# A diffusion-backbone step on one Trainium2 core: expert weights requested in single 1 MB units instead of pairs of 2 MB

## The chip, the cores and the metric

The kernel runs on 1 core of one Trainium2 chip. The metric is the device time of one execution in microseconds (us); several runs are made and their median is given. A profiled execution of the same program gives the trace from which all rows below come.

## What is computed

Two layers work on 384 tokens of width 1024 (128 context tokens, 256 latent tokens), all in float32. Each layer has a modulated attention block with three mixers, then a mixture of 16 experts in which every expert chooses 48 tokens (32 of the latent, 16 of the context tokens). The expert part is what matters here:

```python
def expert_choice_ffn(h, p):
    ...
    aff = jax.nn.softmax((xs @ p['w_router']).astype(jnp.float32), axis=-1)
    gate, idx = lax.top_k(aff.T, cap)
    xe = xs[idx]
    hg = jnp.einsum('ecd,edf->ecf', xe, p['w_gate'])
    hu = jnp.einsum('ecd,edf->ecf', xe, p['w_up'])
    ye = jnp.einsum('ecf,efd->ecd', jax.nn.silu(hg) * hu, p['w_down']) * gate[..., None].astype(h.dtype)
    out = jnp.zeros_like(xs).at[idx.reshape(-1)].add(ye.reshape(-1, d))
```

Each expert has three matrices of 1024 x 1024, 4 MB each, read from HBM once per layer: 16 experts x 12 MB in each of 2 layers.

## The kernel before

**Units and buffers.** All weights are packed on the host into units of 128 partitions x 2048 float32, 1 MB each. An expert has 12 units (4 of each matrix, two blocks of 128 input rows each), a layer has 192 expert units. SBUF holds 18 buffers of one unit: buffers 0 to 7 lie in the tensor `ring`, buffers 8 to 17 in free places of the tensor `arena`; the last ten become free only when the attention block of the layer has finished with what lies there.

**The plan.** `placed` (L277) runs on the host when the program is built. It writes a list `order` of requests: layer, units, buffers, and how often each buffer must have been read before. For every layer the attention units come first, in a ring of eight buffers; then the last vectors of this layer and the first units of the next (`ahead`); then the 192 expert units in turns over the 18 buffers. In layer 0 the first two turns of expert units (36 units), in layer 1 the first 32 units are single requests. From there on the plan of before takes buffers in `pairs`: two buffers that are neighbours in SBUF get two consecutive units in one request of 2 MB. Eight pairs and two single buffers (11 and 12) make one turn. The last 12 units of a layer are single again. `packed_experts` (L381) lays the units of one request out in HBM so that each partition's share of the request is contiguous: 16 KB for a pair, 8 KB for a single.

**The queue.** SyncE (SP) walks `order` (L707) and issues every weight request on one DMA queue, q1, in program order. Ahead of a request it waits until each buffer of it has been read (L720), and the first time in a layer also for what lay in an `arena` buffer:

```python
for i, use in zip(group, taken):
    if use:
        sp.wait_ge(used[i].s, use)
...
i = group[0]
if unit[0] == "expert":
    c0, c1 = unit[1] * P * SLOT, (unit[1] + len(units)) * P * SLOT
    sp.dma_start(span(group), a["w_exp"][l, c0:c1].rearrange("(p n) -> p n", p=P))\
        .then_inc(filled[i].s, 16)
```

The expert requests are L728, those of attention weights L732, of vectors L739. After the fourth unit of layer 1's first projection (`("c0", 3)`) SP waits for the last combine of layer 0 (`comb_mm`) before it asks for the vectors.

**The reader.** TensorE (PE) waits in `arrived` (L1826) for the request that holds a unit, and `wide` (L2475) multiplies it: 4 calls a unit, each two MATMUL rows of the profile, all on L2482. The first three units of a matrix release their buffer (`used`) with their last product; the fourth is put into `owed`, and the next product that goes through `settle` (L1834) releases it. The last unit of a layer is thus released by the first product of the last combine (L2565). In layer 1 the first projection is `project` (L1992, products on L2005), which reads the units c0, 0 to 3.

Of the kernel before, what the change touches and what calls it, by code (L numbers as in the profile page):

```python
# [25 lines left out]
DEPTH = 2  # L26
# [15 lines left out]
RING = 6  # L42
# [234 lines left out]
def placed(extra):  # L277

    place, order, uses, loads, last = {}, [], [0] * (SLOTS + extra), [0] * (SLOTS + extra), {}

    def put(layer, units, slots):

        loads[slots[0]] += 1
        for unit, slot in zip(units, slots):
            place[layer, unit] = slot, slots[0], loads[slots[0]], uses[slot] + 1
        order.append((layer, units, slots, [uses[slot] for slot in slots]))
        for slot in slots:
            uses[slot] += 1
            last[slot] = len(order)

    for layer in range(DEPTH):
        two = sorted(range(0, RING, 2), key=lambda i: min(last.get(i, i - SLOTS), last.get(i + 1, i - SLOTS)))
        ring = [two[0], two[1], two[1] + 1, two[2], two[2] + 1, two[0] + 1] + list(range(RING, SLOTS))
        body = [u for u in PLAN if u[0] != "gain2" and (layer == 0 or u[:2] != ("ada", 0))]
        whole = body.index(("ada", 1, KC - 1))
        turn = [n % SLOTS for n in range(whole)] + [4]
        turn += [(5, 0, 1, 2, 4, 3)[n % RING] for n in range(len(body) - len(turn))]
        for unit, n in zip(body, turn):
            put(layer, [unit], [ring[n]])
        at = [place[layer, u][0] for u in body[-RING:]]  # L300
        ahead = [(layer, ("gain2", u)) for u in range(4)]
        if layer + 1 < DEPTH:
            ahead += [(layer + 1, ("ada", 0, k)) for k in range(KC)]
        experts = [("expert", n) for n in range(ALL_EXP)]
        sooner, later, last_open = [9, 10, 8, 16, 6, 7, 15, 17], at[0:2] + [12, 13], at[2:6] + [14]
        if layer + 1 < DEPTH:
            turn = sooner + [11] + later[0:1] + last_open + later[1:]
        else:
            turn = sooner + [11] + later + last_open
        for slot in (sooner + later if layer + 1 < DEPTH else turn) + turn:  # L310
            of, unit = ahead.pop(0) if ahead else (layer, experts.pop(0))
            put(of, [unit], [slot])
        once_more = turn if layer + 1 < DEPTH else []
        pairs = [sorted(at[n:n + 2]) for n in range(0, RING, 2)] + [[6, 7], [9, 10], [13, 8], [15, 14], [16, 17]]
        assert all(b == a + 1 for a, b in pairs[:4])
        turn = sorted(pairs + [[11], [12]], key=lambda group: max(turn.index(slot) for slot in group))
        for slot in once_more:
            put(layer, [experts.pop(0)], [slot])
        n = 0
        while experts:  # L320
            slots = turn[n % len(turn)]
            n += 1
            for part in [slots] if len(experts) > 12 else [[slot] for slot in slots[:len(experts)]]:
                put(layer, [experts.pop(0) for _ in part], part)
        order.append((layer, None, None, None))
    return place, order

# [53 lines left out]
def packed_experts(w):  # L381

    parts = [w[n].reshape(DEPTH, NE, 4, 2, P, D).transpose(0, 1, 2, 4, 3, 5) for n in ("w_gate", "w_up", "w_down")]
    units = np.stack(parts, 2).reshape(DEPTH, ALL_EXP, P, SLOT)
    out = np.zeros((DEPTH, ALL_EXP, P * SLOT), np.float32)
    for layer, group, _, _ in placed(EXTRAS)[1]:
        if group and group[0][0] == "expert":
            n, m = group[0][1], len(group)
            out[layer, n:n + m] = units[layer, n:n + m].transpose(1, 0, 2).reshape(m, P * SLOT)
    return out.reshape(DEPTH, ALL_EXP * P * SLOT)  # L390
# [41 lines left out]
def backbone(nc, a):  # L432
    ctx = ExitStack()
    with ctx:
# [160 lines left out]
        filled = [sem(f"filled{i}") for i in range(len(slots))]  # L595
        used = [sem(f"used{i}") for i in range(len(slots))]
        place, order = placed(EXTRAS)

        def span(group):
# [2006 lines left out]
```

How the kernel before makes its waits and increments, by code:

```python
        @block.sync  # L693
# [16 lines left out]
                    continue  # L710
                unit = units[0]
                if unit == ("c0", 0) and l == 0:
                    sp.dma_start(CST[:, 0:C_SEL], a["constants"][:, 0:C_SEL]).then_inc(const_in.s, 16)
                    for t in range(1, NT):
                        sp.dma_start(X[:, t], a["x_sample"].rearrange("b (t p) d -> t p (b d)", p=P)[t - 1])\
                            .then_inc(x_in[t].s, 16)
                for i, use in zip(group, taken):
                    if use:
                        sp.wait_ge(used[i].s, use)
                    if i in waiting and (unit[0] in ("expert", "gain2") or of > l):
                        apart(sp)
                        for signal, count in waiting.pop(i):
                            sp.wait_ge(signal.s, signal.at(l, count))
                i = group[0]
                if unit[0] == "expert":
                    c0, c1 = unit[1] * P * SLOT, (unit[1] + len(units)) * P * SLOT
# [2 lines left out]
                else:  # L730
                    w = unit_width(unit)
                    sp.dma_start(slots[i][:, 0:w], w_att[of, UNIT[unit], :, 0:w]).then_inc(filled[i].s, 16)
                    if unit in (("c0", 3), ("c1", 3)):
                        if l and unit[0] == "c0":
                            sp.wait_ge(comb_mm.s, comb_mm.at(l, 0))
                        for name, dst in (("norms", GNS), ("small", VEC), ("cached", CTX)) if unit[0] == "c0" else \
                                (("keyval", UKVS), ("bias", BR)):
```

## Time and profile before

| what | us |
|---|---|
| median of 3 runs | 1883.65 (1882.49 to 1886.97) |
| profiled execution, its own time | 1885.0 |
| its span in the trace | 1883.2 |
| PE busy (93% of the span) | 1751.7 |
| VectorE busy | 682.8 |
| ScalarE busy | 333.3 |
| GpSimd busy | 361.6 |

The span is from the first to the last instruction of the trace. PE's granted clock was 0.989 of full speed in the mean. Queue q1 moved 535.65 MB in the span. Busy shares of the whole span mix stages: attention (about 0 to 440 us and 950 to 1340 us), where the requests come in bursts, and the expert stages (about 500 to 950 us and 1430 to 1870 us), where they form one long stream.

### The profile page before, as it was taken

The page shows a single profiled execution, that of the slowest core. Times are in us where ns is not written, and L with a number is a line of the kernel's source. Part 1 is how long each engine was busy: PE and PEld are TensorE (multiplying, and loading weights), DVE is VectorE, ACT ScalarE, POOL GpSimd, SP SyncE. Part 2 cuts the span into 40 slices and gives each one's busy share as a digit, 9 for nine tenths or more (in the row PEclk, how much of TensorE's full clock was granted, in tenths as well). Part 3 has the DMA queues.
Part 4 walks back from the last instruction along what each step waited for, and adds up shares of the span by engine and source line. Part 5 has one row for each costly group of instructions (what it writes and reads, how often), then busy time and mean ns, then how long its engine had stood idle before and what let it go on. Part 6 is the DMA issues. An engine that isn't in the chain of part 4 may idle for free.

```text
span 1883.2 us, 22029 instructions
## 1 busy us (share of the span) xinstructions
PE 1751.7 (93%) x8734; PEld 984.7 (52%) x8734; DVE 682.8 (36%) x1405; ACT 333.3 (18%) x826; POOL 361.6 (19%) x389
## 2 busy tenths in 40 slices
PE   7999999999998998889899999999999999897886
PEld 5667877784533333233256588788744333332322
DVE  2355547742412212121134564667433121211213
ACT  3232213220301000000022331232112010100101
POOL 0634654320000000000006546624100000000000
PEclk9999999999999999999999999999999999999999
DMA  9255231249699999999960732322548999999996
GB/s 370 110 193 207 96 114 55 81 182 420 233 426 429 430 428 429 430 429 429 425 227 39 291 126 79 130 84 110 235 185 349 430 429 429 429 429 429 429 428 291
DMA packets 59380, 541.18 MB, mean 287 GB/s; under 512 B 7128, under 2 KB 7560, under 8 KB 14480
## 3 DMA queue, kind: packets, MB, share of 16 engines
q1 hardware_dynamic: 57744, 535.65, 68.9%
q0 software_dynamic: 1536, 4.13, 0.6%
q8 instruction: 71, 1.16, 0.2%
q14 instruction: 29, 0.24, 0.0%
HBM read 536.54 MB, written 3.21 MB: 287 GB/s over the span
## 4 chain that ended last, share of the span: by engine, by line
PE 78%; DMA 12%; DVE 4%; SPq 3%; ACT 2%; issue 1%; DVEq 0%; ACTq 0%
PE banks L2482 25%; PE banks L2043 10%; DMA arena<-in_w_exp 7%; PE banks L2095 7%; PE banks L2067 6%; PE banks L2005 5%; PE banks L1852 4%; PE banks L2410 4%; DMA ring<-in_w_exp 4%; SPq L728 3%; PE banks L2565 3%; PE banks L1960 2%; PE banks L2268 2%; PE banks L2209 1%; PE banks L2455 1%; DMA ring<-in_w_att 1%
## 5 line engine op out<-in xcount | busy, mean ns | idle before, releaser
L2482 PE MATMUL banks<-arena 128*64 128x512 f32 x1680 | 379.8, 597 | 26.3 <-DMA arena<-in_w_exp 16.8
L2482 PE MATMUL banks<-ring,arena 128*64 128x512 f32 x1392 | 317.7, 601 | 24.7 <-DMA ring<-in_w_exp 12.2
L2482 PEld LDWEIGHTS banks<-arena 128*64 128x64 f32 x1680 | 117.4, 137 | 269.8 <-issue 220.4
L2482 PEld LDWEIGHTS banks<-ring,arena 128*64 128x64 f32 x1392 | 97.7, 138 | 224.3 <-issue 178.4
L1788 DVE TENSOR_TENSOR arena<-banks,arena 32x512 f32<-32x512 f32 (+1 forms) x128 | 87.9, 687 | 264.8 <-PE banks L2482 263.5
L1852 PE MATMUL banks<-arena 128*128 128x128 f32 (+3 forms) x734 | 106.9, 280 | 26.9 <-DVE arena L1773 18.6
L1852 PEld LDWEIGHTS banks<-arena 128*128 128x128 f32 (+3 forms) x734 | 83.5, 141 | 88.1 <-issue 38.2
L2095 PE MATMUL banks<-arena,ring 128*128 128x384 f32 x384 | 126.8, 488 | 0.0
L859 POOL COPY arena<-arena 128x32 f32<-128x32 f32 x4 | 0.8, 211 | 593.8 <-ACT arena L1126 593.5
L1242 ACT ACTIVATE arena<-banks 128x512 f32<-128x512 f32 x32 | 19.1, 597 | 512.8 <-PE banks L2482 512.8
L2043 PE MATMUL banks<-ring 128*128 128x192 f32 x544 | 96.8, 328 | 1.2 <-DVE arena L1448 1.2
L2095 PEld LDWEIGHTS banks<-arena,ring 128*128 128x128 f32 x384 | 72.1, 190 | 48.9 <-issue 1.5
L1773 DVE TENSOR_TENSOR arena<-arena,banks 128x512 f32<-128x512 f32 x32 | 22.0, 688 | 205.7 <-PE banks L2482 205.7
L2005 PE MATMUL banks<-ring,arena 128*128 128x384 f32 (+1 forms) x288 | 90.9, 474 | 0.7 <-ACT arena L988 0.7
L2043 PEld LDWEIGHTS banks<-ring 128*128 128x128 f32 x544 | 89.0, 190 | 3.2 <-DVE arena L1448 1.6
L964 POOL TENSOR_TENSOR arena<-arena 128x1024 f32<-128x1024 f32 x1 | 2.4, 2367 | 439.8 <-DVE arena L1798 439.8
L2410 PE MATMUL banks<-ring,arena 128*128 128x512 f32 x192 | 85.2, 596 | 1.2 <-DVE arena L1448 1.2
L1770 DVE TENSOR_TENSOR arena<-banks,arena 128x512 f32<-128x512 f32 x32 | 22.1, 691 | 173.3 <-ACT arena L1242 173.3
L1038 ACT ACTIVATE arena<-banks,arena 128x384 f32<-128x384 f32 x144 | 71.4, 509 | 20.4 <-DVE arena L1388 20.1
L2565 PE MATMUL banks<-arena 128*128 128x512 f32 (+1 forms) x112 | 53.2, 631 | 21.8 <-DVE arena L1788 18.7
L2005 PEld LDWEIGHTS banks<-ring,arena 128*128 128x128 f32 x288 | 54.2, 190 | 35.1 <-issue 1.5
L1386 DVE TENSOR_REDUCE arena<-banks 128x1 f32<-128x384 f32 x144 | 58.5, 461 | 27.2 <-PE banks L2209 16.4
(269 smaller groups left out, 2229.1 us busy)
## 6 DMA issues: line engine op xcount, KB each, us to landing
arena<-in_w_exp SPq DMA_DIRECT2D x65, 2048.0 KB, 30.6
ring<-in_w_exp SPq DMA_DIRECT2D x65, 2048.0 KB, 29.4
ring<-in_w_att SPq DMA_DIRECT2D x80, 1024.0 KB, 6.8
arena<-in_w_exp SPq DMA_DIRECT2D x80, 1024.0 KB, 23.5
ring<-in_w_exp SPq DMA_DIRECT2D x44, 1024.0 KB, 13.1
ring<-in_w_att SPq DMA_DIRECT2D x26, 768.0 KB, 8.2
arena<-in_w_att SPq DMA_DIRECT2D x12, 1024.0 KB, 11.0
ring<-in_w_att SPq DMA_DIRECT2D x8, 672.0 KB, 9.5
```

Of the source, the lines that this page charges most:

```text
L728: sp.dma_start(span(group), a["w_exp"][l, c0:c1].rearrange("(p n) -> p n", p=P))\
L1038: ins = nc.scalar.activation(PB[:, b, lo:hi], PS[:, 2 * m + bank, c:c + hi - lo], ACT.Exp, scale=SCALE[kind], bias=NB[:, b, r:r + 1], accu ...
L1386: ins = nc.vector.reduce_max(MX[:, b, r:r + 1], PS[:, 2 * m + bank, c:c + w], AX)
L1788: ins = nc.vector.tensor_tensor(y[32 * e:32 * e + hi - lo, BF * h:BF * h + BF], PS[64 * h + lo:64 * h + hi, 5], G2[64 * h + lo:64 * h + hi ...
L1852: return pe.transpose(out, src, IDT[0:rows, 0:rows])
L2005: ins = pe.matmul(ps[:, 0:width], hT[:, k, P * t:P * t + P], slots[n][:, c0:c0 + width], start=k == 0, stop=k == KC - 1)
L2043: ins = pe.matmul(ps[:, 0:HALF], lhs[:, k], rhs[:, k], start=k == 0, stop=k == 3)
L2067: ins = pe.matmul(ps[:, 0:HALF], lhs[:, k], rhs[k], start=k == 0, stop=k == 3)
L2095: ins = pe.matmul(ps[:, 0:TOK], w[:, k, P * (c % 4):P * (c % 4) + P], o[:, k], start=k == 0, stop=k == 3)
L2410: ins = pe.matmul(ps, MG[:, k, P * t:P * t + P], slots[n][:, c0:c0 + BF], start=k == 0, stop=k == KC - 1)
L2482: ins = pe.matmul(PS[64 * h:64 * h + 64, bank], lhs(k), slots[i][:, c0:c0 + BF], start=k == 0, stop=k == KC - 1)
L2565: ins = pe.matmul(combine_bank(g, n)[:, c:c1], w, YS[0 if t else 1][:, BF * h + c:BF * h + c1], start=True, stop=True)
```

## The change

The pairs go. After the same first turns every expert unit is a request of its own, into the next buffer of the same turn over 18 buffers. The sum of bytes, the units' order and PE's instructions in their order stay; which buffer holds which unit differs.

```diff
--- before.py
+++ after.py
@@ -310,18 +310,10 @@
         for slot in (sooner + later if layer + 1 < DEPTH else turn) + turn:
             of, unit = ahead.pop(0) if ahead else (layer, experts.pop(0))
             put(of, [unit], [slot])
-        once_more = turn if layer + 1 < DEPTH else []
-        pairs = [sorted(at[n:n + 2]) for n in range(0, RING, 2)] + [[6, 7], [9, 10], [13, 8], [15, 14], [16, 17]]
-        assert all(b == a + 1 for a, b in pairs[:4])
-        turn = sorted(pairs + [[11], [12]], key=lambda group: max(turn.index(slot) for slot in group))
-        for slot in once_more:
-            put(layer, [experts.pop(0)], [slot])
         n = 0
         while experts:
-            slots = turn[n % len(turn)]
+            put(layer, [experts.pop(0)], [turn[n % len(turn)]])
             n += 1
-            for part in [slots] if len(experts) > 12 else [[slot] for slot in slots[:len(experts)]]:
-                put(layer, [experts.pop(0) for _ in part], part)
         order.append((layer, None, None, None))
     return place, order
```

**SP where layer 0's pairs begin.** Each row is one request with the buffers whose reading it waits for (`used9` is buffer 9). Before, one whole turn of 18 buffers (lines are numbered as in the kernel before):

```order
L728 DMA arena<-in_w_exp 128x4096 [waits used10,used9]
L728 DMA ring<-in_w_exp 128x4096 [waits used7,used6]
L728 DMA arena<-in_w_exp 128x4096 [waits used17,used16]
L728 DMA arena<-in_w_exp 128x2048 [waits used11]
L728 DMA ring<-in_w_exp 128x4096 [waits used5,used4]
L728 DMA ring<-in_w_exp 128x4096 [waits used1,used0]
L728 DMA arena<-in_w_exp 128x4096 [waits used14,used15]
L728 DMA ring<-in_w_exp 128x4096 [waits used3,used2]
L728 DMA arena<-in_w_exp 128x2048 [waits used12]
L728 DMA arena<-in_w_exp 128x4096 [waits used8,used13]
```

The same place in the change (its line numbers are smaller by 8), the first 12 of 18:

```order
L720 DMA arena<-in_w_exp 128x2048 [waits used9]
L720 DMA arena<-in_w_exp 128x2048 [waits used10]
L720 DMA arena<-in_w_exp 128x2048 [waits used8]
L720 DMA arena<-in_w_exp 128x2048 [waits used16]
L720 DMA ring<-in_w_exp 128x2048 [waits used6]
L720 DMA ring<-in_w_exp 128x2048 [waits used7]
L720 DMA arena<-in_w_exp 128x2048 [waits used15]
L720 DMA arena<-in_w_exp 128x2048 [waits used17]
L720 DMA arena<-in_w_exp 128x2048 [waits used11]
L720 DMA ring<-in_w_exp 128x2048 [waits used2]
L720 DMA ring<-in_w_exp 128x2048 [waits used5]
L720 DMA ring<-in_w_exp 128x2048 [waits used4]
```

Ten requests a turn have become 18, each with one wait, and the turn is that of the two turns ahead of it.

**SP at the border of the layers.** Before, from the last five expert units of layer 0 to the first second-projection unit of layer 1:

```order
L728 DMA ring<-in_w_exp 128x2048 [waits used4]
L728 DMA ring<-in_w_exp 128x2048 [waits used5]
L728 DMA ring<-in_w_exp 128x2048 [waits used0]
L728 DMA ring<-in_w_exp 128x2048 [waits used1]
L728 DMA arena<-in_w_exp 128x2048 [waits used15]
L732 DMA ring<-in_w_att 128x1344 [waits used2]
L732 DMA ring<-in_w_att 128x1344 [waits used4]
L732 DMA ring<-in_w_att 128x1344 [waits used5]
L732 DMA ring<-in_w_att 128x1344 [waits used0]
L739 DMA arena<-in_w_vec 128x768 [waits comb_mm]
```

In the change:

```order
L720 DMA arena<-in_w_exp 128x2048 [waits used17]
L720 DMA arena<-in_w_exp 128x2048 [waits used11]
L720 DMA ring<-in_w_exp 128x2048 [waits used2]
L720 DMA ring<-in_w_exp 128x2048 [waits used5]
L720 DMA ring<-in_w_exp 128x2048 [waits used4]
L724 DMA ring<-in_w_att 128x1344 [waits used0]
L724 DMA ring<-in_w_att 128x1344 [waits used2]
L724 DMA ring<-in_w_att 128x1344 [waits used3]
L724 DMA ring<-in_w_att 128x1344 [waits used4]
L731 DMA arena<-in_w_vec 128x768 [waits comb_mm]
```

The four c0 units of layer 1 go to buffers 0, 2, 3, 4 instead of 2, 4, 5, 0; the last of them now takes the buffer of the last expert unit of layer 0.

## Rows read from the trace of the kernel before

**Rows 1.** The page's forty slices of the span, 47.08 us each.
```profile
PE   7999999999998998889899999999999999897886
...
DMA  9255231249699999999960732322548999999996
GB/s 370 110 193 207 96 114 55 81 182 420 233 426 429 430 428 429 430 429 429 425 227 39 291 126 79 130 84 110 235 185 349 430 429 429 429 429 429 429 428 291
```

**Rows 2.** The chain in order of time, ends of both layers: start us, us, what.
```profile
915.21 29.82 DMA arena<-in_w_exp
945.08 1.96 PE banks L2482 x8
...
1824.44 11.03 SPq L728
...
1839.80 26.36 DMA ring<-in_w_exp
1866.20 1.94 PE banks L2482 x8
```

**Rows 3.** Page's groups of instructions, expert products: busy us, mean ns, idle before, releaser.
```profile
L2482 PE MATMUL banks<-arena 128*64 128x512 f32 x1680 | 379.8, 597 | 26.3 <-DMA arena<-in_w_exp 16.8
L2482 PE MATMUL banks<-ring,arena 128*64 128x512 f32 x1392 | 317.7, 601 | 24.7 <-DMA ring<-in_w_exp 12.2
```

**Rows 4.** DMA view, stretches of pairs: 568 to 908 us, then 1476 to 1832.
```profile
DMA packets 11153, 145.89 MB, mean 429 GB/s; under 512 B 1240, under 2 KB 1240, under 8 KB 1240
q1 hardware_dynamic: 11140, 145.69, 100.5%
...
DMA packets 11649, 152.80 MB, mean 429 GB/s; under 512 B 1297, under 2 KB 1297, under 8 KB 1297
q1 hardware_dynamic: 11634, 152.58, 100.5%
```

**Rows 5.** SP's waits: line, who released it: us in total, times, longest us.
```profile
SPq L720 <- PE banks L2482: 435.9, 108, 12.5
SPq L728 <- PE banks L2482: 153.0, 74, 11.2
```

**Rows 6.** The expert requests' line L728: issue ns min/median/max, who waited, time to landing.
```profile
L728 SPq DMA_DIRECT2D ring<-in_w_exp x109: 327/328/11025, 441.2 to 1839.8; - x109
...
  PEld banks L2482: 65.0, 47
  PE banks L2482: 29.0, 33
...
DMA to landing us min/median/max: 4.7/27.4/40.9
```

**Rows 7.** Page's DMA issues of pairs: count, KB each, median us to landing.
```profile
arena<-in_w_exp SPq DMA_DIRECT2D x65, 2048.0 KB, 30.6
ring<-in_w_exp SPq DMA_DIRECT2D x65, 2048.0 KB, 29.4
```

**Rows 8.** DMA view, singles: 521 to 560, 1441 to 1471, 915 to 941, 1838 to 1860.
```profile
DMA packets 2271, 16.57 MB, mean 425 GB/s; under 512 B 253, under 2 KB 253, under 8 KB 253
...
DMA packets 1748, 12.76 MB, mean 425 GB/s; under 512 B 191, under 2 KB 191, under 8 KB 191
...
DMA packets 1517, 11.05 MB, mean 425 GB/s; under 512 B 166, under 2 KB 166, under 8 KB 174
...
DMA packets 1287, 9.39 MB, mean 427 GB/s; under 512 B 142, under 2 KB 142, under 8 KB 142
```

**Rows 9.** Timeline of SP, then PE, at the border: start us, us, what.
```profile
921.46 21.83 SPq L732 DMA_DIRECT2D ring<-in_w_att  x4
953.99 1.28 SPq L739 DMA_DIRECT2D arena<-in_w_vec  x3
...
948.57 5.39 PE L2565 MATMUL banks<-arena 128*128 128x256 f32 x14 [1.55 <-issue]
...
955.97 4.22 PE L2005 MATMUL banks<-ring,arena 128*128 128x336 f32 x14 [0.74 <-ACT arena L988]
```

## The prediction

> **What bounds the kernel now.** Start with the strip of forty slices [rows 1]: the DMA engines run at nine tenths or more, at 426 to 430 GB/s, in two long plateaus, one per layer, and TensorE (PE) is busy nearly everywhere. A busy PE alone does not say who sets the time, so the chain comes next [rows 2]. In both layers its last link before the final products is the landing of an expert weight: in layer 0 a request issued at 915.21 us takes 29.82 us, and eight products start on it at 945.08 us; in layer 1 one issued at 1839.80 us takes 26.36 us, and products start at 1866.20 us, 17 us before the end of the span. The groups of instructions [rows 3] show the same from PE's side: 16.8 and 12.2 us of its idle time ahead of the expert products (L2482) end with a landing. So both expert stages end when the last of their bytes has arrived. PE is ahead of the stream, and what PE waits inside the stage is no reserve as long as the stream itself never stops.
>
> Does it stop? The pairs flow from about 568 to 908 us and from 1476 to 1832 us. In these windows the queue q1 is in use for 100.5% of the time of 16 engines [rows 4]; there is no gap that an earlier request could fill. SP does wait a great deal for buffers, 435.9 us at L720 and 153.0 us at L728 [rows 5], and PE waits 65.0 + 29.0 us for the landings [rows 6]; but the median expert request lands 27.4 us after its issue [rows 6], against some 5 us that 2 MB need at 429 GB/s. Five or six pairs are in the queue at any time. The waits of SP are upstream of a full queue.
>
> **The change, part by part.** (1) *130 requests of 2 MB become 260 of 1 MB* [rows 7]. By the plan's table 292 units of 1.0486 MB stand in the two pair stages, 144 in layer 0 and 148 in layer 1: the 130 pairs and 32 singles that stood between them. Everything before and after them (the first one or two turns of buffers, the last 12 units) is single already. In bytes the stages are 306.2 MB, as before.
>
> (2) *Rate.* Rows of 16 KB become rows of 8 KB: 11153 packets, less 1240 small ones, carry 145.89 MB in the first window, 14.7 KB each [rows 4], while in a window of singles 2271 less 253 carry 16.57 MB, 8.2 KB each [rows 8]. The rate of the pair stages is (145.89 + 152.80) MB over (340 + 356) us, which is 429.1 GB/s [rows 4]. Singles under the same full load stand in four windows, two ahead of the pairs and two behind them: 16.57 MB in 39 us, 12.76 in 30, 11.05 in 26 and 9.39 in 22 [rows 8], that is 424.9, 425.3, 425.0 and 426.8 GB/s, together 49.77 MB in 117 us, 425.4 GB/s. All four are lower than both windows of pairs. So the 306.2 MB take 713.5 us now and 719.8 us after: **+6.3 us**, 3.1 in layer 0 and 3.2 in layer 1. Nothing hides it, for the stream is what both stages end with. Bounds: with the slowest of the four windows +7.2 us, with the fastest +3.9 us; I take the mean of all, as the windows are short.
>
> The Trainium skill has a reason for a difference: "DMA: Bandwidth & Descriptors", section "Why small descriptors are slow (HBM only)", puts a fixed overhead of about 3 cycles on each packet, beside one cycle per 32 bytes. An estimate from that figure is 518 cycles for two packets of 8 KB against 515 for one of 16 KB, 0.6% of the pairs' time or +3.7 us, against the 0.9% of the windows; the sum keeps to the windows.
>
> (3) *SP's work.* 130 DMA instructions more. An issue that finds room takes 0.33 us (the median of L728 is 328 ns [rows 6]), so 43 us more of an engine that spends over 580 us waiting on L720 and L728 [rows 5]: nothing on the path. The number of waits on buffers stays the same, but each stands before its own request instead of two before one. An issue can also be held: the longest took 11.03 us, at 1824.44 us, where singles fill the queue [rows 2]. With units half the size this will come more often. SP has only expert requests behind such an issue, and a held issue means a queue full of work, so I cost it at nothing; if the queue ran dry instead, each dry microsecond would count in full.
>
> (4) *Earlier requests.* No request waits for the later of two buffers, and the first half of a pair lands about 2.4 us sooner. While the stream is full this changes when PE waits, not when the last unit lands: zero.
>
> (5) *Other buffers, other order.* In the pair stages a layer now walks its 18 buffers in one fixed turn. At the border of the layers layer 1's ring starts at buffer 0 instead of 2, and its fourth weight unit (c0, 3) goes into buffer 4, which held the very last expert unit, instead of buffer 0. The release comes with the first combine product, at 948.57 us, about 949 us at its end, instead of before the four requests that ended issuing at 943.3 us [rows 9]. SP's next instruction, the request of vectors at 953.99 us, waits for the combine anyway, and the quickest expert request landed in 4.7 us [rows 6], so the unit is there by 953.7 us; the first product that reads such weights starts at 955.97 us [rows 9]. Cover 2.3 us, cost zero; without that cover a us or two.
>
> *Sum:* the profiled execution took 1885.0 us, its span 1883.2 us; +6.3 gives 1891.3 us for such an execution. That execution lies 1.35 us above the median of the runs, 1883.65 us. Against the median the forecast is **1890.0 us** (1889.95), +0.33%.
>
> **Rivals.** *No cost of rate.* The four windows are short and stand at the stages' ends, where PE's pattern differs; the pairs' 429.1 may be what a long stream of anything reaches. Then nothing changes: 1883.7 us. For it: a window of 30 us holds a dozen requests. Against it: both directions of the border agree, pairs to singles at 915 us and singles to pairs at 560 and 1471 us. The Trainium skill would side with this one: "DMA: Bandwidth & Descriptors", section "Specifications", gives 512 bytes as the least transfer for line rate, and both sizes are far above; no run before shows a long stream of singles.
>
> *Faster, PE sets the pace.* If the stages ended with PE's work, the finer landings would take away waits: up to the 29.0 us of idle PE at L2482 that end with landings [rows 3], giving 1854.7 us. It decides from the point where the last landing comes before PE has finished the units ahead of it. Against it: in both layers the last eight products start within 0.05 us of the landing in the chain [rows 2].
>
> *Slower by far, each request pays its start.* A request alone needs 4.7 us [rows 6] where 1 MB takes 2.5 us in the stream; with 2.2 us exposed on each of 130 added requests it would be +286 us, 2170 us. It needs a queue with one request in it. Against it: the singles of the four windows already flow without that gap [rows 8]. The Trainium skill, in "DMA: Bandwidth & Descriptors", section "Measured (HBM→SBUF, 128 partitions, SWDGE, issued from GpSimd)", has 341 GB/s for transfers of 1 MB, which no row of these SP requests bears out.
>
> *The border.* If the late buffer 4 holds layer 1 up after all, some 2 us come on top, 1892 us.
>
> **How the numbers follow.** A measurement of this kernel tells about 0.3% from no change, 5.65 us, so the line lies at 1889.3 us, just under the forecast. The cost of rate gets 0.72, of which 0.56 above the line (the sum, and its upper bound of 1890.9 us) and 0.16 below (its lower bound, 1887.6 us). No cost gets 0.20, of which 0.19 within the line and 0.01 faster; PE's pace 0.03, faster; the exposed start 0.02, slower; the border 0.03, split 0.01 slower and 0.02 within. Together faster 0.04, same 0.37, slower 0.59. The range takes the bounds of the rate, 1887.6 to 1890.9 us, widened above by half the spread of the three runs (4.48 us) to 1893 us, and reaches below to 1883 us for the greater part of the case without cost; what stays outside is the faster case, the two extremes and the lower edge, under 0.2. The likeliest case's own range is 1885 to 1893 us.
>
> **What would show it.** Right: no 2048 KB rows; the DMA strip as full as now, with the plateaus at 425 or 426 instead of 429 GB/s; layer 0's last unit landing about 3 us later, near 948 us, and layer 1's about 6 us later, near 1872 us; the stretch between the plateaus of the same length; the chain with the same two DMA links. Wrong: plateaus still at 429 GB/s (no cost), a DMA share below one in a pair stage (held issues or exposed starts), or products after 945 us that wait for weights of layer 1 (the border).

## The result, and the profile after

The changed kernel takes 1891.08 us (median of 6 runs, 1889.45 to 1892.61), the kernel before on the same chip 1884.49 us: 6.6 us more, ratio 1.0035 with a 95% interval of [1.0024, 1.0045]. The profiled execution has a span of 1890.1 us, 6.9 us more than that of before.

The strip of forty slices of the changed kernel comes first:

```profile
DMA  9245231249699999999960732323548999999997
GB/s 361 117 187 212 95 114 54 83 184 418 241 424 425 426 425 425 425 425 425 426 231 39 289 126 79 132 81 112 240 183 354 424 425 425 424 425 425 425 426 295
```

The digits of the plateaus are as full as in [rows 1], but both plateaus have sunk, from 426 to 430 GB/s before to 424 to 426. A queue that is just as busy moves less. The DMA view of the two windows of [rows 4], 568 to 908 us and then 1476 to 1832 us, says how:

```profile
DMA packets 19837, 144.52 MB, mean 425 GB/s; under 512 B 2207, under 2 KB 2207, under 8 KB 2207
q1 hardware_dynamic: 19824, 144.33, 101.0%
...
DMA packets 20757, 151.31 MB, mean 425 GB/s; under 512 B 2300, under 2 KB 2300, under 8 KB 2300
q1 hardware_dynamic: 20742, 151.09, 100.9%
```

There are 78% more packets and a higher share of busy time, but 1% fewer bytes: (144.52 + 151.31) MB in 696 us is 425.0 GB/s, against 429.1 in [rows 4]. For the 306.2 MB of the pair stages that is 720.4 us instead of 713.5 us, 6.9 us, the whole difference of the spans. The chain in order of time has the same two ends as [rows 2] (start us, us, what):

```profile
919.15 0.04 issue
919.20 29.58 DMA ring<-in_w_exp
948.77 0.04 issue
948.82 1.96 PE banks L2474 x8
```

```profile
1811.46 6.22 SPq L720
...
1831.24 6.22 SPq L720
...
1846.11 26.98 DMA ring<-in_w_exp
1873.08 0.04 issue
1873.13 1.94 PE banks L2474 x8
```

The last products of layer 0 start at 948.82 us instead of 945.08 (3.7 us later), those of layer 1 at 1873.13 instead of 1866.20 (6.9 us later). Nothing between the stages has grown.

What looks alarming and is not: the chain by engine, first of the kernel before, then of the change, has SP's queue (SPq) at 18% instead of 3%:

```profile
PE 78%; DMA 12%; DVE 4%; SPq 3%; ACT 2%; issue 1%; DVEq 0%; ACTq 0%
...
PE 68%; SPq 18%; DMA 7%; DVE 4%; ACT 2%; issue 1%; DVEq 0%; ACTq 0%
```

The expert requests' line (now L720) and SP's wait for the expert products, which answer to [rows 6] and [rows 5], now read

```profile
L720 SPq DMA_DIRECT2D arena<-in_w_exp x212: 327/2103/7617, 439.4 to 1839.7; - x106
L720 SPq DMA_DIRECT2D ring<-in_w_exp x172: 327/2104/6304, 442.2 to 1846.1; - x172
...
  PEld banks L2474: 88.3, 71
  PE banks L2474: 30.3, 60
...
DMA to landing us min/median/max: 4.7/26.2/30.9
```

```profile
SPq L720 <- PE banks L2474: 203.3, 113, 10.7
```

The median issue (the time that SP's DMA instruction takes) is 2.10 us instead of 0.33: SP is now mostly held by a full queue and no longer by unread buffers (203.3 us instead of 435.9 + 153.0). The chain above shows that it is the queue that holds SP, and not SP that is slow: from the issue at 1811.46 us to the one at 1831.24 us eight requests go out, 2.47 us each, and 2.47 us is what one unit of 1.0486 MB takes at 425 GB/s. SP issues as fast as the queue drains. The time to landing is 26.2 us beside 27.4 in [rows 6]; the stream is fed as well as before.

### The profile page after: what moved, and what is told of

It reads as the page before. It is cut to its first block, busy times and chain, and to the rows that moved or that the text cites. A ratio compares the mean times of both kernels' runs of the same rounds, so it can differ in the third digit from the quotient of the medians.

```text
span 1890.1 us, 22029 instructions
## 1 busy us (share of the span) xinstructions
PE 1757.6 (93%) x8734; PEld 982.8 (52%) x8734; DVE 683.0 (36%) x1405; ACT 333.7 (18%) x826; POOL 361.8 (19%) x389
## 2 busy tenths in 40 slices
DMA packets 78100, 541.19 MB, mean 286 GB/s; under 512 B 9208, under 2 KB 9640, under 8 KB 16560
## 4 chain that ended last, share of the span: by engine, by line
PE 68%; SPq 18%; DMA 7%; DVE 4%; ACT 2%; issue 1%; DVEq 0%; ACTq 0%
SPq L720 18%; PE banks L2474 17%; PE banks L2035 10%; PE banks L2087 7%; PE banks L2059 6%; PE banks L1997 5%; DMA ring<-in_w_exp 4%; PE banks L1844 4%; PE banks L2402 4%; PE banks L2557 2%; PE banks L1952 2%; PE banks L2260 2%; PE banks L2201 1%; DMA ring<-in_w_att 1%; DMA arena<-in_w_exp 1%; PE banks L2447 1%
## 5 line engine op out<-in xcount | busy, mean ns | idle before, releaser
L2474 PE MATMUL banks<-arena 128*64 128x512 f32 x1696 | 387.4, 599 | 35.0 <-ACT arena L1240 21.6
L1378 DVE TENSOR_REDUCE arena<-banks 128x1 f32<-128x384 f32 x144 | 58.4, 460 | 27.4 <-PE banks L2201 16.4
## 6 DMA issues: line engine op xcount, KB each, us to landing
arena<-in_w_exp SPq DMA_DIRECT2D x212, 1024.0 KB, 26.2
```

Source lines behind the costliest of these rows:

```text
L1378: ins = nc.vector.reduce_max(MX[:, b, r:r + 1], PS[:, 2 * m + bank, c:c + w], AX)
L2474: ins = pe.matmul(PS[64 * h:64 * h + 64, bank], lhs(k), slots[i][:, c0:c0 + BF], start=k == 0, stop=k == KC - 1)
```

## Experiments

Theory 1: the cost lies in the length of the rows; every DMA packet has a fixed cost, and the change halves the packets of 260 units. Theory 2: every request has a cost. Theory 3: the new turn of buffers, or the time at which the requests go out, costs. The change moves all three at once; the first three runs move them apart. The kernel before had a median of 1885.37 us beside these and the fourth run.

**Short rows in the old requests.**

```diff
-            out[layer, n:n + m] = units[layer, n:n + m].transpose(1, 0, 2).reshape(m, P * SLOT)
+            out[layer, n:n + m] = units[layer, n:n + m].reshape(m, P * SLOT)
...
-                    sp.dma_start(span(group), a["w_exp"][l, c0:c1].rearrange("(p n) -> p n", p=P))\
+                    m = len(group)
+                    sp.dma_start(span(group).rearrange("p (u n) -> p u n", u=m),
+                                 a["w_exp"][l, c0:c1].rearrange("(u p n) -> p u n", u=m, p=P))\
```

> Edit: requests, buffers and waits as before the change (130 requests of 2 MB), but the units of a pair stand one after the other in HBM, so that each partition's share is two rows of 8 KB instead of one of 16 KB. Theory 1 (the cost lies in the length of the rows, some 6 ns of a DMA engine for each added packet): 6 to 7 us over before, ratio 1.0033 to 1.0037, plateaus at 425 GB/s. Theory 2 (each added request costs): as before, ratio 1.000, plateaus at 429. Theory 3 (the new turn of buffers and the earlier requests cost): as before, 1.000.

Measured: 1891.26 us, ratio 1.0032 [1.0020, 1.0044]. The strip of this run and its first window, 568 to 908 us:

```profile
GB/s 369 110 194 205 95 121 48 90 184 413 242 424 425 425 425 425 425 425 426 425 229 39 290 126 79 134 79 112 241 182 355 425 425 425 425 425 426 425 426 293
...
DMA packets 18853, 144.54 MB, mean 425 GB/s; under 512 B 1220, under 2 KB 1220, under 8 KB 1220
```

The packets under 512 B are the semaphore packets, 16 for each request (the whole span has 9208 in the change and 7128 before, 2080 more for 130 more requests). Their number is that of the pairs, 1220 beside 1240 in [rows 4], so the requests are the old ones; only the rows are short, and the plateaus and the time are those of the change. Theories 2 and 3 expected no difference here.

**Two requests with long rows.**

```diff
-        loads[slots[0]] += 1
+        loads[slots[0]] += len(slots)
...
-                    sp.dma_start(span(group), a["w_exp"][l, c0:c1].rearrange("(p n) -> p n", p=P))\
-                        .then_inc(filled[i].s, 16)
+                    m = len(group)
+                    src = a["w_exp"][l, c0:c1].rearrange("(p n) -> p n", p=P)
+                    for part in range(m):
+                        sp.dma_start(span(group)[part::m], src[part::m]).then_inc(filled[i].s, 16)
```

> Edit: buffers and waits as before the change, rows of 16 KB as before, but each pair goes out as two requests of 1 MB, one for the even and one for the odd partitions; both count on the pair's semaphore. Theory 1 (length of the rows): as before, ratio 1.000, plateaus at 429 GB/s. Theory 2 (number of requests): 6 to 7 us over before, 1.0035, plateaus at 425. Theory 3 (turn and time of the requests): as before. A halved set of partitions could also slow a request down by itself; then the plateaus would lie well under 425.

Measured: 1885.35 us, ratio 1.0003 [0.9994, 1.0012]. Its window from 568 to 908 us:

```profile
DMA packets 12130, 145.78 MB, mean 429 GB/s; under 512 B 2219, under 2 KB 2219, under 8 KB 2219
q1 hardware_dynamic: 12116, 145.57, 100.6%
```

As many semaphore packets as in the change (2219 beside 2207), the bytes of the kernel before. Doubling the requests alone costs nothing that shows, by the interval 2.3 us at most; theory 2 falls as an account of the 6.6 us.

**Old waits, new requests.** `place` gets each unit's own buffer and semaphore, the layout is that of single units, and a pair is issued as

```diff
-                    c0, c1 = unit[1] * P * SLOT, (unit[1] + len(units)) * P * SLOT
-                    sp.dma_start(span(group), a["w_exp"][l, c0:c1].rearrange("(p n) -> p n", p=P))\
-                        .then_inc(filled[i].s, 16)
+                    for i, unit in zip(group, units):
+                        c0 = unit[1] * P * SLOT
+                        sp.dma_start(slots[i], a["w_exp"][l, c0:c0 + P * SLOT].rearrange("(p n) -> p n", p=P))\
+                            .then_inc(filled[i].s, 16)
```

> Edit: turn of buffers and waits as before the change (both buffers of a pair must have been read), but each pair goes out as two requests of 1 MB with rows of 8 KB, one unit each with its own semaphore, as in the change. Theory 1 (length of the rows) and theory 2 (number of requests): as after the change, 6 to 7 us over before, ratio 1.0035. Theory 3 (turn and time of the requests): as before, 1.000.

Measured: 1891.62 us, ratio 1.0033 [1.0022, 1.0044]. With the old turn of buffers and the old waits the time is still that of the change: theory 3 falls. The requests' earlier time neither gains nor costs anything that shows.

**Shorter rows still.** In the change, the layout and the request of a single unit are cut in two:

```diff
-                    sp.dma_start(span(group), a["w_exp"][l, c0:c1].rearrange("(p n) -> p n", p=P))\
+                    sp.dma_start(slots[i].rearrange("p (u n) -> p u n", u=2),
+                                 a["w_exp"][l, c0:c1].rearrange("(u p n) -> p u n", u=2, p=P))\
```

> Edit: the change, and in addition each single expert unit comes in rows of 4 KB (two half units one after the other in HBM) instead of 8 KB; the same 384 requests of 1 MB. Theory 1 (length of the rows): the change added 1040 packets to each of 16 engines for 6.6 us, 6.3 ns each; here 3072 more for each, of which those of some 316 units are on the path: about 16 us over after, 22 us over before, ratio near 1.012, plateaus near 415 GB/s. Theory 2 (number of requests) and theory 3 (turn and time): as after the change, 1.0035.

Measured: 1909.72 us, ratio 1.0131 [1.0115, 1.0147], 24.4 us over the kernel before beside it (22 expected). The window from 568 to 908 us:

```profile
DMA packets 36668, 141.51 MB, mean 416 GB/s; under 512 B 2156, under 2 KB 2156, under 8 KB 36655
q1 hardware_dynamic: 36655, 141.32, 102.3%
```

The rate is 416 GB/s with 4 KB, 425 with 8, 429 with 16 (and some singles): the cost follows the number of packets. The next three runs go the other way, with rows longer than those of the kernel before (1884.53 us beside them).

**Longer rows: triples, quads, sixes.** The kernel before, with other groups, and a `span` that takes any number of neighbours:

```diff
-        pairs = [sorted(at[n:n + 2]) for n in range(0, RING, 2)] + [[6, 7], [9, 10], [13, 8], [15, 14], [16, 17]]
+        pairs = [[0, 1, 2], [3, 4, 5], [6, 7], [13, 8, 9], [10, 16, 17], [15, 14]]
```

```diff
+        pairs = [[0, 1, 2, 3], [4, 5, 6, 7], [13, 8, 9], [10, 16, 17], [15, 14]]
```

```diff
+        pairs = [[0, 1, 2, 3], [4, 5, 6, 7], [13, 8, 9, 10, 16, 17], [15, 14]]
```

> Edit: the kernel before, with four requests of 3 MB (rows of 24 KB, buffers 0-2, 3-5, 13-8-9, 10-16-17), two pairs and two singles a turn: 8 requests for 18 units instead of 10. Theory 1 (a fixed 6.5 ns or so of a DMA engine for each packet): 2 x 8 packets fewer for each engine in each of 16.2 turns, 1.7 us under before, ratio 0.999, if a row stays one packet; if long rows are cut into pieces of 16 KB, as before, 1.000. Rival (coarse buffers starve the queue): a DMA share under 1 in the stages and a time over before, by whatever the queue stands dry.

> Edit: the kernel before, with two requests of 4 MB (rows of 32 KB, buffers 0-3 and 4-7), two of 3 MB, one pair and two singles a turn: 7 requests for 18 units instead of 10. Theory 1: 3 x 8 packets fewer for each engine in each of 16.2 turns, 2.5 us under before, ratio 0.9987, if a row stays one packet. Rival (coarse buffers starve the queue): over before, with a DMA share under 1 in the stages.

> Edit: the kernel before, with two requests of 4 MB, one of 6 MB (rows of 48 KB, buffers 13-8-9-10-16-17), one pair and two singles a turn: 6 requests for 18 units instead of 10. Theory 1: 4 x 8 packets fewer for each engine in each of 16.2 turns, 3.4 us under before, ratio 0.998, if a row stays one packet. Rival (coarse buffers starve the queue): over before; most likely here of the three, since 6 units must have been read before the request goes out and 6 must land before the first is read (some 15 us at 429 GB/s).

Measured: triples 1886.00 us, ratio 1.0006 [0.9998, 1.0015]; quads 1890.62 us, 1.0034 [1.0022, 1.0046]; sixes 1910.75 us, 1.0139 [1.0126, 1.0153]. Theory 1's gain is not in the times. It is in the rate, once the stage runs: the quads' window from 568 to 908 us has

```profile
DMA packets 7857, 146.39 MB, mean 431 GB/s; under 512 B 876, under 2 KB 876, under 8 KB 876
q1 hardware_dynamic: 7844, 146.20, 100.2%
```

more bytes than [rows 4]. What is lost is lost where the long requests begin. The stretches around the first of them in either layer, 540 to 580 us and 1460 to 1500 us (us; busy us and count of PE, PEld, DVE, ACT, POOL; granted clock, DMA share, GB/s), of the kernel before:

```profile
540.00:580.00 40.00, 36.93 (x175) 12.44 (x172) 5.50 (x8) 2.37 (x4) 0.00 (x0) 1.00 1.02 429
1460.00:1500.00 40.00, 36.93 (x174) 12.44 (x172) 5.50 (x8) 2.36 (x4) 0.00 (x0) 1.00 1.01 430
```

of the triples:

```profile
540.00:580.00 40.00, 36.92 (x174) 12.44 (x172) 5.50 (x8) 2.37 (x4) 0.00 (x0) 1.00 1.01 418
1460.00:1500.00 40.00, 36.93 (x174) 12.44 (x172) 5.50 (x8) 2.36 (x4) 0.00 (x0) 1.00 1.00 411
```

of the quads:

```profile
540.00:580.00 40.00, 36.93 (x174) 12.44 (x172) 5.50 (x8) 2.36 (x4) 0.00 (x0) 1.00 0.94 390
1460.00:1500.00 40.00, 36.92 (x176) 12.42 (x174) 5.50 (x8) 2.37 (x4) 0.00 (x0) 1.00 0.91 375
```

In the quads the DMA share falls under one, while PE's own busy time in the same stretch is unchanged: the queue stands dry while a long request waits for the last of its buffers. SP's waits at L720 for unread buffers from 530 to 585 us, first in the kernel before, then in the quads (us in total, times, longest us), show it:

```profile
SPq L720 <- PE banks L2482: 21.4, 7, 8.5
...
SPq L720 <- PE banks L2482: 27.3, 4, 15.8
```

For the quads (429 - 390) and (430 - 375) GB/s over 40 us are 1.56 and 2.20 MB, 8.8 us at 429 GB/s; less the 2.5 us that the rows were to give, that is 6.3 us, and 6.1 were measured (1890.62 less 1884.53; the two profiled spans differ by 4.9). For the triples the same sum is 0.44 and 0.76 MB, 2.8 us, less 1.7: 1.1 us, and 1.5 were measured (1.6 between the spans). The sixes have in the same two stretches

```profile
540.00:580.00 40.00, 36.93 (x174) 12.44 (x172) 5.50 (x8) 2.37 (x4) 0.00 (x0) 1.00 0.86 354
1460.00:1500.00 40.00, 38.46 (x182) 12.87 (x180) 7.55 (x11) 1.78 (x3) 0.00 (x0) 1.00 0.82 332
```

and the sum gives 16.1 less 3.4, 12.7 us of the 26.2 measured. The rest is no dry queue, for behind these stretches it is full again, as the first of two more stretches of layer 1 shows; the second, at the end of its expert stage, has no bytes at all, but PE is busy in it:

```profile
1500.00:1600.00 100.00, 86.11 (x401) 32.33 (x397) 20.77 (x35) 7.63 (x16) 0.00 (x0) 0.98 1.00 430
...
1886.00:1894.00 8.00, 7.09 (x32) 2.21 (x32) 0.31 (x1) 1.99 (x3) 0.00 (x0) 1.00 0.00 0
```

So with the sixes the stage no longer ends with the stream. PE's timeline there:

```profile
1865.29 12.20 PE L2482 MATMUL banks<-arena 128*64 128x512 f32 x48 [7.79 <-DMA arena<-in_w_exp]
...
1886.55 7.09 PE L2482 MATMUL banks<-ring,arena 128*64 128x512 f32 x32 [0.68 <-ACT arena L1248]
```

PE stands idle for 7.79 us until a request of 6 MB has landed, then has the products of all six units to do at once (48), and is still at work when the last byte has come. In the kernel before eight products are left at that point [rows 2]. How the 13.5 us beyond the sum divide was not worked out.

**Quads after a turn of pairs.** If the start is what costs, one turn of pairs ahead of the long requests should bring the gain out:

```diff
-            slots = turn[n % len(turn)]
+            slots = turn[n] if n < len(turn) else later_on[(n - len(turn)) % len(later_on)]
```

(`turn` holds the pairs of the kernel before, `later_on` the groups of the quads.)

> Edit: as the run with requests of 4 MB and 3 MB, but in each layer one whole turn of pairs comes first, so that the queue is deep when the first long request has to wait for its buffers. Theory 1 (8 ns of a DMA engine for each packet, as the six traces so far have it: 309 ns for 8 KB, 611 for 16, 912 for 24, 1213 for 32): 3 x 8 packets fewer for each engine in each of 14.2 turns, 2.7 us under before, ratio 0.9985, with no slice of the DMA strip under that of before at the start of the stages. Rival (the long requests starve the queue wherever they stand): at or over before, as the run without the turn of pairs, 1.003.

Measured: 1882.39 us beside 1884.73 us, ratio 0.9992 [0.9983, 1.0001]. Its strip:

```profile
DMA  9345221149699999999960732322548999999996
GB/s 357 123 178 222 96 101 68 69 177 418 250 427 429 431 434 430 430 430 432 423 229 36 291 127 79 127 87 105 234 185 350 430 431 430 431 432 430 431 428 290
```

The slices at the stages' starts are back at 427 and 430 (the quads alone had 394 and 384 in the same slices), and the plateaus behind them stand at 429 to 434, but for their last slices. Against the run of quads alone the turn of pairs is worth some 8 us. Against the kernel before, the 2.7 us expected lie inside the interval, and so does no change at its very edge: the medians speak for a small gain, the interval doesn't decide it. In this run layer 0 no longer ends with a landing either: the chain's last one stands at 904.02 us, 160 expert products follow, and they end at 945.37 us, 1.7 us before those of [rows 2] (945.08 and 1.96), while layer 1, which still ends with a landing, starts its last products 2.6 us earlier (1863.62 against 1866.20). By the chain PE's work, and no longer the stream, sets the end of layer 0 there.

## Why the prediction was right

*The bound.* It rested on the two plateaus being full and on both stages ending with a landing. Both held: the last products moved by 3.7 and 6.9 us, which is what the stream lost.

*Rate (+6.3 us, 3.1 and 3.2).* It was 6.6 us between the medians, 6.9 us between the spans. (Of the 1.1 us from the forecast of 1890.0 us to 1891.08 us, 0.8 is the median of the kernel before, which is 1884.49 us with the later runs and was 1883.65 us when the forecast was made.) The four short windows of singles in the trace of before gave 425.4 GB/s, the long stream 425.0. They were enough because the queue was full in them, at either end of the pair stages. Layer 1's part was 3.2 us (6.93 less 3.74) as predicted; layer 0's was 3.7. At the measured rate of 425.0 GB/s the 144 and 148 units would give 3.4 us in layer 0 and 3.5 in layer 1, so each layer is within 0.3 us of the rate alone. The prediction's windows differ from the pairs in the length of the rows and in the size of the requests, and it did not separate the two; the runs with short rows in old requests and with long rows in new requests show that it is the rows, all of it within what the runs can tell.

*Why a row has a cost.* The packets' records in the traces have these median durations, each packet one row of one partition (8 and 16 KB in the kernel before, 4 KB in the run with shorter rows still, 24, 32 and 48 KB in the triples, quads and sixes):

```
KB   4    8    16   24   32    48
ns   159  309  611  912  1213  1815
```

From 8 KB on, each 8 KB more adds 301 ns, and 8 ns are fixed. 1040 more packets for each of 16 engines are 8.3 us by that figure; 6.6 were seen. The rise of the share from 100.5% to 101.0% says that packets overlap a little more, which goes the right way; the difference is not worked out further. The Trainium skill ("DMA: Bandwidth & Descriptors", section "Why small descriptors are slow (HBM only)") has a fixed overhead for each packet; its 3 cycles gave an estimate of 3.7 us, and the measured 6.6 us are nearly twice that. The runs show that part of a packet's time is fixed, not what inside the DMA engine takes it.

*SP's work (0).* Right, with the side effect that was named: held issues came to dominate (median 2.10 us) and cost nothing: eight of them pass in the time in which eight units land.

*Earlier requests (0).* Right: with the old waits and the new rows the time was the same as with the new waits (1.0033 and 1.0035).

*The border (0).* Right. SP's and PE's timelines of the changed kernel:

```profile
925.45 27.88 SPq L724 DMA_DIRECT2D ring<-in_w_att  x4
957.73 1.28 SPq L731 DMA_DIRECT2D arena<-in_w_vec  x3
```

```profile
952.30 5.39 PE L2557 MATMUL banks<-arena 128*128 128x256 f32 x14 [1.55 <-issue]
...
959.71 4.79 PE L1997 MATMUL banks<-ring,arena 128*128 128x336 f32 x16 [0.75 <-ACT arena L980]
```

The fourth request for layer 1 indeed waits for the first combine product: the four end issuing at 953.33 us, one microsecond after the combine begins, against 943.3 us in [rows 9]. SP's next request waits for the combine until 957.73 us anyway, and the first projection starts at 959.71 us, released by ScalarE and not by a landing; from layer 0's last expert products to it 10.89 us pass in both kernels (959.71 less 948.82, 955.97 less 945.08).

*The rivals.* "No cost of rate", which had 0.20, falls with the plateau of 425 GB/s. So does what stood beside it: the Trainium skill's 512 bytes as the least transfer for line rate ("DMA: Bandwidth & Descriptors", section "Specifications") is no bound for the last per cent here; 4, 8 and 16 KB gave 416, 425 and 429 GB/s. PE's pace falls with the two ends of the chain, where products still wait for the landing, and an exposed start of every request, which asked for 286 us, with the 6.6 us themselves and with the run of twice the requests and long rows.

## What to carry to other kernels

When a stage ends with the landing of its last byte and the DMA share is at one all through, only the bytes and the bytes per packet counted in these runs: ask of a change what it does to the length of each partition's contiguous row, before asking about requests, waits or buffers. Here the rate of the other form could be read from short stretches of the same trace, because the queue was full in them. Longer rows need coarser buffers, and in these runs those cost time at the start of the stream: let the queue get deep with small requests first. Then look at the end of the stage again: with requests of 6 MB, and in layer 0 of the last run, it ended with PE's work and no longer with a landing.

## What the runs showed of the hardware that was not expected

Doubling the number of requests on a full queue cost nothing measurable, at either length of row: 1.0003 with rows of 16 KB (median issue 0.47 us), and with rows of 8 KB, in the old buffers and waits, 1891.62 us beside 1891.26, though there the median issue is held for 2.0 us.

The chain of waits showed SP's queue at 18% instead of 3% for a change in which SP cost nothing. That share did not follow the number of requests alone: it was 3% with twice the requests and long rows, 8% with the old requests and short rows, 13% with both, and 33% with rows of 4 KB, where the median unit landed 18.2 us after its issue instead of 26.2. At 425 and 416 GB/s that is some 11 units in the queue and some 7: in these runs the full queue held fewer units when their rows were shorter.

And requests over every second partition alone, 64 rows of 16 KB, ran at the same 429 GB/s as those over all 128.
